# Row-half pairs for attention scores, linear outputs and chunk sums; forget sums and decay sums reach the partitions another way

### What is the reference?

```python
# first block, gated delta rule: 8 heads, chunks of 64
g = jnp.cumsum(g, axis=-1)
diff = g[..., :, None] - g[..., None, :]
decay = jnp.where(causal, jnp.exp(jnp.where(causal, diff, 0.0)), 0.0)

# second block, each layer, linear attention: 4 heads of 64 x 128, five chunks (16, 4 times 64)
u = jnp.einsum('bhntk,bhntv->bhnkv', k * jnp.exp(log_end - log_b), v)
s = d_c[..., None] * s + u_c                               # for each chunk
o = einsum('bhntk,bhnkv->bhntv', q, states)

# second block, each layer, forgetting attention: 8 heads of width 64
c = jnp.cumsum(log_f, axis=1)
logits = q_b @ kf * dh ** -0.5 + c_b[..., None] - c_k      # -inf where the key is later
out = jax.nn.softmax(logits, axis=-1) @ vf
```

### Which lines change?

Scores of two heads are computed in one stage, one head in each row half of the array; so are the outputs of two linear heads, and the sums `gla_u` of two chunks. The forget sums no longer ride in the score product. Eight DMAs, one for each head, copy them to all 128 partitions of `fsum`. GpSimd adds the mask to them into the logits' tile (`fox_base`), and VectorE adds scores and query term to that. `fqx` and `fkx` shrink to `fq` and `fk` without zero halves; `spread` writes them in one instruction instead of two, and the stage `fox_zero` goes. The decay sums are copied by `dg_gb` alone, and `dg_decays` reads them by halves. The planner's estimates change too (`spread` 0.78 to 0.4, `gla_o` 1.35 to 1.8 for two heads, `fox_scores` 0.95 to 1.0 for two heads, `dg_gb` 1.65 to 0.9, `dg_decays` 2.0 to 2.4, `fox_base` 2.2).

```diff
     # plan
-        o.lands(("fox_c_there", l), 0.2)
+        o.lands(("fox_c_there", l), 6.0)
...
+    def fox_base(l, h):
+        yield from need(("fox_c_there", l))
+        if h >= NFOX:
+            yield from need(("fox_out", l, (h - NFOX) // 2))
+        yield from do("fox_base", l, h)
...
     def fox_pair(l, j):
+        for h in (2 * j, 2 * j + 1):
+            go(fox_base(l, h))
+        yield from need(("spread", l, "fq", j), ("spread", l, "fk", j))
+        if j:
+            yield from need(("fox_base", l, 2 * j))
+        yield from grab(("fox", l, 2 * j), 3)
+        yield from grab(("fox", l, 2 * j + 1), 2)
+        yield from do("fox_scores", l, j)
...
     # SyncE
             def fox_c(l):
                 sp.wait_ge("forget_v", 6 * l + 4)
-                sp.wait_ge("fox_zero", 6)
                 if l:
-                    sp.wait_ge("fox_scores", FOX_HEADS * l)
-                for r, row in enumerate(EXTRA):
-                    e.dma_start(by_parity(fkx)[row:row + 1, r, :, :], thin[4 * r:4 * r + 4, 4, :]).then_inc(S["fox_c"], 16)
+                    sp.wait_ge("fox_base", 3 * FOX_HEADS * l)
+                for h in range(FOX_HEADS):
+                    e.dma_start(fsum[:, h, :], thin[h:h + 1, 4:5, :].broadcast_to([1, P, LEN2])).then_inc(S["fox_c"], 16)
...
     # TensorE
             def dg_gb(g):
...
                 for hh in range(2):
-                    mm(b[:, hh * SEQ:(hh + 1) * SEQ], C("ident", 1, rows=8, at=2 * g + hh).broadcast_to([8, P]), g_rows)
-                for hh in range(2):
-                    for r in range(2):
-                        t = mm(c[half(r), hh * P:(hh + 1) * P], C("ident", 1, rows=8, at=2 * g + hh).broadcast_to([8, CH]), rows[:, r])
+                    t = mm(b[:, hh * SEQ:(hh + 1) * SEQ], C("ident", 1, rows=8, at=2 * g + hh).broadcast_to([8, P]), g_rows)
...
-            def gla_u(l, c):
+            def gla_u(l, i):
...
                 for h in range(GLA_HEADS):
-                    i, o0 = h // 2, 64 * (h % 2)
-                    t = mm(b[o0:o0 + 64, i * P:(i + 1) * P], gkt[r0:r0 + n, j, h * 64:(h + 1) * 64], gvt[r0:r0 + n, j, h * P:(h + 1) * P])
+                    for r in range(len(chunks)):
+                        rows = slice(CH * r, CH * r + n)
+                        t = mm(b[r][half(h), (h // 2) * P:(h // 2 + 1) * P], gkt[rows, i, h * 64:(h + 1) * 64], gvt[rows, i, h * P:(h + 1) * P])
...
-            def gla_o(l, h):
+            def gla_o(l, i):
...
                 for c in range(5):
                     a, n = (0, META) if c == 0 else (META + (c - 1) * CH, CH)
-                    t = mm(b[:, a:a + n], hist[o0:o0 + 64, 2 * c + i, :], gq[o0:o0 + 64, i, a:a + n])
+                    for r in range(2):
+                        t = mm(b[r][:, a:a + n], hist[half(r), 2 * c + i, :], gq[half(r), i, a:a + n])
...
-            def fox_scores(l, h):
+            def fox_scores(l, j):
...
                 for at_, (a, w), n, tile, mask_at in PIECES:
-                    t = mm(b[0:w, at_:at_ + n], fqx[:, h, a:a + w], fkx[:, h, 0:n])
+                    for r in range(2):
+                        t = mm(b[r][0:w, at_:at_ + n], fq[half(r), j, a:a + w], fk[half(r), j, 0:n])
...
     # VectorE: dg_decays, two of four operations become four on half the partitions; fox_max
-                    stt(L[0:w, at_:at_ + n], b[0:w, at_:at_ + n], cq, C("fox_mask", n, rows=w, at=mask_at), ALU.add, ALU.add).then_inc(S["fox_max"], 1)
+                    stt(L[0:w, at_:at_ + n], b[0:w, at_:at_ + n], cq, L[0:w, at_:at_ + n], ALU.add, ALU.add).then_inc(S["fox_max"], 1)
...
     # GpSimd
+            def fox_base(l, h):
+                L = fl[:, h % NFOX, :]
+                pool.wait_ge("fox_c", 16 * FOX_HEADS * (l + 1))
+                if h >= NFOX:
+                    pool.wait_ge("fox_out", at("fox_out", l, (h - NFOX) // 2))
+                for at_, (a, w), n, tile, mask_at in PIECES:
+                    e.tensor_tensor(L[0:w, at_:at_ + n], fsum[0:w, FORGET_ROW[h], 0:n], C("fox_mask", n, rows=w, at=mask_at), ALU.add).then_inc(S["fox_base"], 1)
```

More of the change, by code:

```diff
@@ L112 @@
 DVE half_gate merged_b merged dg_qk_unit dg_decays dg_qe dg_am dg_qkt dg_kwd dg_lm dg_xx dg_vb dg_vn dg_state dg_o_sum dg_o_scaled dg_o_gain
-DVE fox_zero mix ln_center ln_scaled ffn_taps down norm_x forget_v gla_v gla_kd gla_state no_gain fox_max fox_recip final
-POOL ln_res pre_sum x_lo_even u_lo oa_lo merged_lo late_sum ffn_mul no_gate fox_scaled
+DVE mix ln_center ln_scaled ffn_taps down norm_x forget_v gla_v gla_kd gla_state no_gain fox_max fox_recip final
+POOL ln_res pre_sum x_lo_even u_lo oa_lo merged_lo late_sum ffn_mul no_gate fox_base fox_scaled
 PE unit ada_cols delta_turn band_scores band_turn band_out vb_turn dg_norm dg_gb dg_kk dg_turned
@@ L143 @@
 for _line in """
-DMA load 0.1 early_load 0.1 small_load 0.1 bias_load 0.1 fox_c 0.5 late_load 0.1 store 0.1
+DMA load 0.1 early_load 0.1 small_load 0.1 bias_load 0.1 fox_c 0.8 late_load 0.1 store 0.1
 ACT split_hi 1.05 c_act 0.4 x_hi_even 0.42 x_hi_odd 0.42 x_alpha 1.9 rows 0.8 table_exp 1.3 table_silu 1.3 rows_a 0.8
@@ L148 @@
 ACT dg_wt 0.4 dg_u_keep 0.62 dg_minus_w 0.7 dg_o_square 1.4 dg_o_rsqrt 0.45 u_hi 0.44 ln_square 0.65 ln_rsqrt 1.0 ln_out 0.59 sum_square 0.43
-ACT xr_hi 0.45 rms_rsqrt 1.0 ffn_first 0.57 ffn_silu 0.45 thin 0.8 scaled 0.4 spread 0.78 tokens_raw 0.4 tokens_keep 0.55 forget_log 1.3 gla_log 2.0
+ACT xr_hi 0.45 rms_rsqrt 1.0 ffn_first 0.57 ffn_silu 0.45 thin 0.8 scaled 0.4 spread 0.4 tokens_raw 0.4 tokens_keep 0.55 forget_log 1.3 gla_log 2.0
 ACT gla_decay 1.25 gla_k_keep 0.55 gr_silu 1.15 no_square 0.43 no_rsqrt 1.0 fox_exp 1.3 fox_keep 0.8
@@ L152 @@
 DVE vb_keep 0.42 conv_a_taps 1.52 band_max 1.15 band_recip 0.17 ob_lo 0.42 half_gate 0.2 weigh_b 0.7 branch_a 0.95
-DVE dg_qk_unit 1.55 dg_decays 2.0 dg_qe 0.75 dg_am 2.25 dg_qkt 0.42 dg_kwd 1.25 dg_lm 0.45 dg_xx 0.65 dg_vb 0.68 dg_vn 0.44 dg_state 0.62
-DVE xr_lo 0.55 rescale 0.5 ln_rescale 0.5 meta_rescale 0.2 fold 0.2 fox_zero 1.1 dg_qq 0.5 dg_o_sum 0.6 dg_o_scale 1.45 dg_o_gain 0.85 mix 0.5 ln_center 0.69 ln_scale 0.69 ffn_taps 1.05 down 0.48 norm_x 0.53 forget_bias 0.4 forget_sum 1.5
+DVE dg_qk_unit 1.55 dg_decays 2.4 dg_qe 0.75 dg_am 2.25 dg_qkt 0.42 dg_kwd 1.25 dg_lm 0.45 dg_xx 0.65 dg_vb 0.68 dg_vn 0.44 dg_state 0.62
+DVE xr_lo 0.55 rescale 0.5 ln_rescale 0.5 meta_rescale 0.2 fold 0.2 dg_qq 0.5 dg_o_sum 0.6 dg_o_scale 1.45 dg_o_gain 0.85 mix 0.5 ln_center 0.69 ln_scale 0.69 ffn_taps 1.05 down 0.48 norm_x 0.53 forget_bias 0.4 forget_sum 1.5
 DVE forget_cols 0.3 gla_bias 0.5 gla_sums 3.7 gla_kd 0.76 gla_state 0.62 no_gain 0.53 fox_max 1.95 fox_recip 0.27 final 0.5
-POOL ln_res 1.25 pre_sum 0.85 x_lo_even 0.88 late_sum 1.95 merged_lo 1.5 oa_lo 0.9 ffn_mul 0.82 u_lo 1.03 no_gate 0.8 fox_scale 2.1
-PE ada_cols 0.46 delta_turn 0.6 vb_turn 0.2 band_scores 0.7 band_turn 0.4 band_out 0.9 dg_norm 1.6 dg_gb 1.65
+POOL fox_base 2.2 ln_res 1.25 pre_sum 0.85 x_lo_even 0.88 late_sum 1.95 merged_lo 1.5 oa_lo 0.9 ffn_mul 0.82 u_lo 1.03 no_gate 0.8 fox_scale 2.1
+PE ada_cols 0.46 delta_turn 0.6 vb_turn 0.2 band_scores 0.7 band_turn 0.4 band_out 0.9 dg_norm 1.6 dg_gb 0.9
 PE dg_kk 1.2 dg_kt 0.5 dg_x_turn 0.58 dg_w 0.58 dg_xl 1.0 dg_vt 0.58 dg_kw 0.98 dg_u 0.65 dg_v 0.5 dg_s 0.52 dg_o 0.5
-PE dg_ot 0.4 x_sum 0.6 ln_sum 1.0 tokens_turn 0.35 forget_turn 0.3 gla_alpha 0.7 gla_k_turn 0.35 gla_u 0.65 gla_o 1.35
-PE ada_direct 2.0 no_sum 0.6 fox_scores 0.95 fox_turn 0.8 fox_out 1.9 unit 0.7
+PE dg_ot 0.4 x_sum 0.6 ln_sum 1.0 tokens_turn 0.35 forget_turn 0.3 gla_alpha 0.7 gla_k_turn 0.35 gla_u 0.7 gla_o 1.8
+PE ada_direct 2.0 no_sum 0.6 fox_scores 1.0 fox_turn 0.8 fox_out 1.9 unit 0.7
 """.strip().splitlines():
@@ L583, in spread @@
         return evac
[L585 to L589, removed]
     def scaled(l, name, n0=0):
@@ L806, in delta_group @@
         yield from grab(("dg_gb", g), 1)
-        yield from grab(("dg_gc", g))
         yield from do("dg_gb", g)
-        r = yield from do("dg_decays", g)
-        give(("dg_gc", g), "dg_decays", 4 * r - 1)
+        yield from do("dg_decays", g)
         yield from grab(("dg_kk", g))
@@ L837, in delta_group @@
         yield from need(("dg_vb", g))
-        yield from grab(("dg_u", g), 3)
+        yield from grab(("dg_u", g), 2)
         go(delta_values(g))
@@ L1021, in gla @@
         yield from need(*[("tokens_keep", l, "gv", n) for n in range(4)])
[L1022 to L1025, removed]
-        yield from need(("gla_state", l, 4), ("scaled", l, "gq", 0), ("scaled", l, "gq", 1))
[L1027 to L1030, removed]
+        for i, pair in enumerate(((0,), (1, 2), (3, 4))):
+            yield from grab(("gla_u", l, pair[0]), len(pair) - 1)
+            if i:
+                yield from grab(("gla_u", l, pair[1]))
+            yield from do("gla_u", l, i)
+            for c in pair:
+                go(gla_state(l, c))
+        yield from need(("gla_state", l, 4), ("scaled", l, "gq", 0), ("scaled", l, "gq", 1))
```

(80 more changed lines are left out.)

### Where does the old version spend its time?

The page is one execution under the profiler, slowest core; times in us unless marked ns, Lnnn a source line. Parts: engine busy times, 40 slices in busy tenths (PEclk is TensorE's granted clock), DMA queues, the critical chain, the costliest instruction groups (busy, mean ns, idle before and its releaser), DMA issues.

```text
span 1364.8 us, 27661 instructions
## 1 busy us (share of the span) xinstructions
PE 1312.9 (96%) x11272; PEld 1255.5 (92%) x11272; DVE 924.4 (68%) x1536; ACT 782.1 (57%) x1460; POOL 502.0 (37%) x521
## 2 busy tenths in 40 slices
PE   6898999999999799999899999999999999999997
PEld 6898888888999799999887989999999898999997
DVE  6886685866466797767784458667578445876765
ACT  2554655644564565645667567546468656764643
POOL 0699999892032241302125031304042403140403
PEclk9899999999999999999989999999999999999999
DMA  9766544452555256665413345555554243566551
GB/s 384 260 225 225 188 160 133 152 159 79 170 185 175 89 171 212 187 180 155 148 51 105 125 137 164 178 172 181 153 177 146 85 132 102 178 191 187 182 164 58
DMA packets 63502, 221.92 MB, mean 163 GB/s; under 512 B 7904, under 2 KB 10000, under 8 KB 62352
## 3 DMA queue, kind: packets, MB, share of 16 engines
q1 hardware_dynamic: 63376, 220.15, 50.6%
HBM read 219.06 MB, written 1.05 MB: 161 GB/s over the span
## 4 chain that ended last, share of the span: by engine, by line
PE 84%; POOL 7%; DVE 5%; ACT 1%; DMA 1%; SPq 1%; issue 1%; DVEq 0%; POOLq 0%; ACTq 0%
PE bank L1443 81%; POOL w_ada_late L2774 3%; PE bank L1446 2%; POOL arena L2776 2%; DVE weights_lo L2222 2%; DVE arena L2230 1%; SPq L1391 1%; POOL arena L2811 1%; DMA arena<-in_w_early 1%; DMA w_ada_late<-in_w_late 0%; ACT arena L1806 0%; DVE residual L2230 0%; POOL arena L2772 0%; DVE residual L2222 0%; DVE small L2686 0%
## 5 line engine op out<-in xcount | busy, mean ns | idle before, releaser
L2222 DVE TENSOR_TENSOR weights_lo<-raw_weights,weights_hi 128x1024 fp32r<-128x1024 f32 (+1 forms) x367 | 456.8, 1248 | 233.6 <-ACT weights_hi L1812 233.2
L1812 ACT CAST weights_hi<-raw_weights 128x1024 fp32r<-128x1024 f32 (+1 forms) x367 | 378.5, 1033 | 373.4 <-PE bank L1443 363.9
L1443 PE MATMUL bank<-hin_hi,weights_hi 128*128 128x256 f32 (+2 forms) x1576 | 469.0, 298 | 9.7 <-POOL hin_lo L2741 4.4
L1443 PE MATMUL bank<-hin_hi,weights_lo 128*128 128x256 f32 (+2 forms) x1576 | 452.6, 287 | 0.0
L1443 PE MATMUL bank<-hin_lo,weights_hi 128*128 128x256 f32 (+2 forms) x1576 | 451.5, 286 | 0.0
L1443 PE MATMUL bank<-u_hi,weights_hi 128*128 128x256 f32 (+3 forms) x1312 | 379.6, 289 | 9.5 <-POOL u_lo L2741 6.4
L1443 PE MATMUL bank<-u_lo,weights_hi 128*128 128x256 f32 (+3 forms) x1312 | 373.2, 284 | 0.0
L1443 PE MATMUL bank<-u_hi,weights_lo 128*128 128x256 f32 (+3 forms) x1312 | 373.1, 284 | 0.0
L1443 PEld LDWEIGHTS bank<-hin_hi,weights_hi 128*128 128x128 f32 x1576 | 302.8, 192 | 20.1 <-issue 10.7
L1443 PEld LDWEIGHTS bank<-hin_lo,weights_hi 128*128 128x128 f32 x1576 | 302.9, 192 | 1.2 <-issue 0.5
L1443 PEld LDWEIGHTS bank<-hin_hi,weights_lo 128*128 128x128 f32 x1576 | 302.6, 192 | 0.0
(11 more groups left out here) (148 smaller groups left out, 1077.7 us busy)
## 6 DMA issues: line engine op xcount, KB each, us to landing
raw_weights<-in_weights SPq DMA_DIRECT2D x343, 512.0 KB, 3.7
w_ada_late<-in_w_late SPq DMA_DIRECT2D x32, 512.0 KB, 3.8
raw_weights<-in_weights SPq DMA_DIRECT2D x24, 384.0 KB, 3.0
arena<-in_w_early SPq DMA_DIRECT2D x8, 1024.0 KB, 11.6
arena<-in_bias SPq DMA_DIRECT2D x8, 256.0 KB, 3.6
residual<-in_x SPq DMA_DIRECT2D x1, 1024.0 KB, 13.9
out_x<-residual SPq DMA_DIRECT2D x8, 128.0 KB, 2.0
constants<-in_consts SPq DMA_DIRECT2D x1, 952.0 KB, 15.5
```

The costliest lines, as they stand in the source:

```text
L1443: return e.matmul(dst, left, right, start=start, stop=stop, skip_group_check=skip)
L1812: e.copy(unit_hi(i), unit_raw(i)).then_inc(S["split_hi"], 1)
L2222: return e.tensor_tensor(dst, a, b, op)
```

### How long did it take before?

| quantity | value |
|---|---|
| time, median of 3 (lowest to highest) | 1365.06 us (1363.9 to 1367.59) |
| profiled execution, its own time | 1366.58 us |
| its span in the trace | 1364.8 us |
| TensorE matmul busy | 1312.9 us, 96% |
| VectorE busy | 924.4 us, 68% |
| ScalarE busy | 782.1 us, 57% |
| GpSimd busy | 502.0 us, 37% |
| share of TensorE in the chain that ended last | 84% |
| mean granted clock | 0.985 of full speed |

### What happened to the run time?

The kernel now needs 3.6% more time.

| | before | after |
|---|---|---|
| time, median of 4 (lowest to highest) | 1366.32 us (1363.9 to 1367.78) | 1414.7 us (1414.05 to 1415.85) |
| ratio, 95% interval | | 1.0362 (1.0344 to 1.038) |
| profiled execution, its span | 1366.58 us, 1364.8 us | 1414.05 us, 1412.3 us |
| mean granted clock | 0.985 | 0.968 |

A forecast was written before the change was run, and what follows sets the result against it. TensorE, its matmuls busy 96% of the span, was taken to bound the kernel. Savings of 7.5, 3.5, 1.5 and 3 us summed to 15.5 us, with 1 us net left for stalls; forecast 1350.5 us, range 1345 to 1358 us.

The forecast's parts named there:

- what TensorE saves reaches the end nearly one for one: Whole kernel: time saved in TensorE's stream shortens the total nearly one for one, unless a new wait eats it.
- The sum of 15.5 us: TensorE's stream: scores 7.5 us, linear outputs 3.5, chunk sums 1.5 and decay copies 3 saved.
- Scores: Attention scores of two heads: 2.05 us becomes an estimated 1.05 us a pair, eight times, 7.5 us saved.
- decay copies: Decay copies, 1.71 us a group: 8 of 12 records go, about 0.75 us, four times, 3 us saved.
- Linear outputs: Linear heads' outputs, 1.32 us a head: a pair takes some 1.75 us, saving 0.9 us, four times, 3.5 us.
- Chunk sums: Chunk sums, 0.66 us each: pairing saves perhaps 0.4 us a pair, four times, 1.5 us.
- 0.076 us a record: Rate for linear outputs, taken from a stage of paired blocks that ran 28 records in 2.12 us.
- I leave 1 us net for stalls: Whole kernel: allowance of 1 us for new waits, net of work that ScalarE and VectorE lose.
- The copies' 1.1 MB: Eight broadcast copies a layer, 1.1 MB, on the queue that feeds the weights; listed against the saving.
- Some twenty units follow before the attention's result is needed: First heads wait for the broadcast copies, but some twenty units follow before the attention's result is needed.
- The forecast's own way to the other side: Both layers: late copies and queued base sums stall TensorE over 8 us each, about 1370 us; slower by over 0.3%: 0.05.
- 2 us a head: GpSimd, 37% busy, gets some 2 us a head for the new base sums; listed against the saving.

### Why was the prediction wrong?

It forecast 1350.5 us (1345 to 1358); measured were 1414.7 us.

Main cause. Eight copies a layer spread the summed forget values, each from one partition to 128. They move 27 GB/s, take 40.6 us in the first layer, and stop all engines: TensorE waits 33.3 us in the first layer and 28.8 us in the second before the scores of the second pair of heads, 62.1 of the 64.8 us by which its idle time grew. With copies of the same size that read constants from all 128 partitions (which leaves the forget sums out) they were there in 6.7 us, and the kernel took 1352.77 us. It isn't the single partition that limits them: reading from the four neighbours 0 to 3 the kernel took 1428.96 us, from partitions 0, 4, 8 and 12 it took 1365.65 us.

- That what TensorE saves reaches the end nearly one for one: right. With the forget and score part put back alone the kernel took 1354.97 us, 11.6 us under the kernel before, where TensorE's rows promise 10.2 us.
- The sum of 15.5 us that TensorE saves: right in size, 17.6 us by the rows after. Scores gave 7.4 us (forecast 7.5), decay copies 2.4 (3). Linear outputs gave 5.2 us, not 3.5: two heads on the two row halves took 1.33 us, as long as one head had. Chunk sums gave 2.6 us, not 1.5, for the same reason. For two linear heads the forecast had put 1.75 us, though its own 0.076 us a record makes 1.52 us for 20 records.
- "I leave 1 us net for stalls": this is the step that failed. The copies' 1.1 MB were named, but given no duration. The kernel before had no copy of that form from which to take one, and the rate of all transfers, 163 GB/s over the span and mostly weights, says nothing of a transfer out of one partition. TensorE's idle time grew by 64.8 us.
- "Some twenty units follow before the attention's result is needed": this looks at where the result is needed and not at the order. TensorE runs its stages in one fixed order, and the scores of the second pair stand early in it, behind banks that the first row maxima free. When the planner was told 40 us instead of 6, units (pieces of the large weight products) went ahead of the scores and the kernel took 1383.96 us. It stayed 17 us above the kernel before: no weight load was issued for the 28.6 us in which the copies were, and TensorE waited 35.3 us for split weights in place of 3.7.
- The forecast's own way to the other side, late copies that hold banks and stall TensorE by over 8 us a layer, giving 1370 us, was the mechanism. Its size was a third to a quarter of the true one, and its chance of 0.05 was far too low for a term with no measured duration.
- GpSimd's base sums (forget sum plus mask), "2 us a head" and thought free: not the cause, but not free either. With fast copies the kernel's median was only 2.2 us under that of the kernel with the old forget part, though paired scores save 7.4 us in TensorE's rows. In that kernel's profiled execution one VectorE operation beside the base sums took 3.93 us instead of 0.70, and TensorE waited 5.7 us behind it. Its runs scatter from 1349.32 to 1358.68 us, so how much of the 5 us this explains stays open.

### What carries over to other kernels?

A copy from one partition to all partitions is priced by its source: look for a row of a transfer with the same source before you call it hidden (four neighbouring partitions were no faster here than one), and give a term without a measured duration a wide range. An engine with a fixed order stops at the first stage that waits, so ask where the next stage that needs the late data stands, not when its result is needed; and ask what else waits in the queue behind a slow transfer.

### What did the runs show of the hardware?

- The rate of a copy inside the memory depends on which source partitions it reads: 27 GB/s from one at a time, 25 GB/s from partitions 0 to 3, up to 97 GB/s from 0, 4, 8 and 12. Eight copies of 136 KB lasted 40.6, 46.4 and 13.7 us, and 6.7 us from all 128. The Trainium skill, page "SBUF — State Buffer", section "Door 1: The DMA port swizzle", gives 27.2 GB/s a port and puts 0 to 3 on one port and 0, 4, 8, 12 on four. The runs agree: 25 to 27 GB/s on one, and nearly four times that on four. Both runs with four source partitions kept about four DMA engines busy, so whether four ports or four engines hold the 97 GB/s isn't shown.
- The busy share of the DMA engines says little of what they move: 81% at 27 GB/s in the changed kernel, 20% at 25 GB/s from partitions 0 to 3, 27% at 97 GB/s from 0, 4, 8 and 12. The page "DMA: Bandwidth & Descriptors" of the Trainium skill, section "Rules for kernel authors", says that an outermost dimension below 16 confines a copy to at most that many engines. The two copies with four as outer dimension agree: 20% of 16 is 3.2 engines, and from 692 to 704 us of the faster one the queue's packets took 25.1% of 16, which is 4.0 engines.
- In fp32, matmuls of 64 rows that alternate between the two row halves cost no more than half of them alone: 20 records in 1.33 us against 10 in 1.32 us, 16 in 0.67 us against 8 in 0.66 us.
- A VectorE operation with both inputs in SBUF took 3.93 us beside GpSimd's sums and 0.70 us without.
